# Memory keys and values of a streaming encoder as three one-pass products: a prediction and its test

## The chip, the cores and the metric

The kernel runs on one core of a Trainium2 chip. The metric is the device time of one execution in microseconds (us). TensorE (PE) multiplies matrices and turns tiles, VectorE (DVE) and ScalarE (ACT) move and combine data, GpSimd (POOL) does small vector work, SyncE (SP) issues most of the weight transfers. Each engine works through its own instructions in order and waits on semaphores for the others.

## The reference

One inference step of a two-layer encoder runs over 384 tokens (256 of a prompt, 128 of eight samples) with 1024 features. For this change the following lines of a layer matter; the memory of 256 tokens is the same in both layers, its weights are not:

```python
qa, ka, va, qb, kb, vb, gb, ca, cb = jnp.split(h @ w_in, splits, axis=-1)   # 2816 columns
o_c = silu(layer_norm(depthwise_conv31(ca * sigmoid(cb))))                  # 31 taps
mk, mv = mem_prompt @ wx_k[l], mem_prompt @ wx_v[l]      # (256, 1024) each, also outputs
y = concat(band_attention, retention, o_c) @ w_out
xp = xp + cross_attention(rms_norm(xp), mk, mv, wx_q[l], wx_o[l])
```

All data are fp32, and all the keys and values computed are outputs as well.

## The kernel before, in words

A layer begins with a mixing stage: the input projection in six chunks of columns, the memory keys, band attention, retention and convolution, the memory values, and the output projection. Cross attention and a feed-forward part follow. The order of the work on each engine is written out by hand, and a list of PSUM jobs gives each result its bank and the engine that empties it.

**Two ways to multiply.** Most products are already made of one-pass fp32r matmuls. A weight slab of 4 x 128 rows by 512 columns (1 MB) comes into one of four ring slots. ScalarE copies it to its *high part* (`mix_high`, L967, instruction L975), which is rounded to fp32r. VectorE writes the difference over the slab as its *low part* (`mix_low`, L977, instruction L980). TensorE then makes high x high, high x low and low x high (`matmul3`, L1162 to L1166). The memory keys and values are the exception: they multiply the raw fp32 slabs of `wx_k` and `wx_v` by the raw turned memory (`product`, L1115, matmul L1126, and L1546 for the last values). The compiler makes two recorded matmuls of each such fp32 one.

**The slabs.** In a layer the mixing stage takes twelve slabs of `w_in` (numbers 0 to 11; 10 and 11 are 256 columns wide), four of `wx_k` (here K0 to K3), two of cached keys, two of `wx_v` (V0, V1), two of cached values, two more of `wx_v` (V2, V3) and four of `w_out` (O0 to O3). SyncE loads a slab when TensorE has read the one four places before it. A *half* below is the work of one slab for the memory: 4 rows of blocks by 2 token tiles.

**The taps.** VectorE makes the convolution in 62 taps (two groups of channels with 31 taps each). A tap is two instructions, L2368 for the prompt and L2370 for the samples. Low parts 7 to 11 stand at fixed places among the taps, in the table `between` (L2352): 11 stands before tap 48.

**Beside them.** POOL turns the retention queries and keys by their angle (L2680 to L2686) while VectorE is at its taps. The memory itself is turned once (L1323, in layer 0), ScalarE copies it into `memT`, and both layers read it. The keys (`mk`) lie in the arena where the attention scores are written later. So VectorE waits at L2382 for the transfer of the keys to DRAM before it writes scores (L2387).

**Late in the stage.** VectorE makes the decayed queries (L2453), then the low parts of the sample values (L2460), then three rounds of group norm (L2466 to L2479), each waiting for a reciprocal root from POOL (L2725, L2727). POOL's masked keys (L2718) stand before its first root. VectorE then updates the retention state (L2482), and after that it splits O0 and O1. TensorE makes the values of the second 512 columns in two halves (L1546) around the state products and two turned tiles.

Of the kernel before, what the change touches and what calls it, by code (L numbers as in the profile page):

```python
# [24 lines left out]
P = 128  # L25
# [6 lines left out]
NT = 3  # L32
# [101 lines left out]
def psum_jobs():  # L134
# [39 lines left out]
    for l in range(DEPTH):  # L174
# [9 lines left out]
        for c in range(2, len(IN_CHUNKS)):  # L184
            if l == 0 and c in (3, 4):
                for j in (2 * c - 6, 2 * c - 5):
                    one(("memT", j), "a")
# [217 lines left out]
def hybrid_encoder(nc, a, o, scratch):  # L405
# [13 lines left out]
    with ExitStack() as ctx:  # L419
# [20 lines left out]
        memT = memT_[:, :].rearrange("p (k n) -> p k n", k=KC)  # L440
        mem_kv = sb("mem_kv", 4 * D)
# [70 lines left out]
        svals = ktA.rearrange("p n b k -> p (n b k)")[:, BH * BV:BH * BV + 512]  # L512
        cw = cut(m.take(2 * 32), b=2)
# [28 lines left out]
        mem_kv_r = nc.alloc_sbuf_tensor_at("mem_kv_low_parts", [P, 4 * D], F32R, offset=mem_kv_at)  # L542
        ring_r = nc.alloc_sbuf_tensor_at("ring_low_parts", [P, R * SLAB], F32R, offset=ring_at)
# [33 lines left out]
        slots3 = [at0 + j * SLAB for j in range(3)]  # L577
        mix_high_at = [slots3[m % 3] for m in range(2 * len(IN_CHUNKS) + 2)] + [2 * NT * D, 2 * NT * D - SLAB]
# [44 lines left out]
        s_mopart = sem("mix_result_high_part_ready")  # L623
        s_relr = sem("rel_rows_in")
# [331 lines left out]
        MIX = 2 * len(IN_CHUNKS)  # L956
        MIX_SLABS = [[s for s, sl in enumerate(SLABS) if sl[0] in ("w_in", "w_out") and sl[2][0] == l] for l in range(DEPTH)]
        PER_LAYER = len(MIX_SLABS[0])

        def mix_parts(l, m):  # L960

            s = MIX_SLABS[l][m]
            w, at_ = 4 * SLABS[s][2][4], (s % R) * SLAB
            high = arena_r[:, mix_high_at[m]:mix_high_at[m] + w]
            return ring[:, at_:at_ + w], high, ring_r[:, at_:at_ + w]

        def mix_high(act, l, m):  # L967
# [3 lines left out]
            if MIX <= m < MIX + 2:  # L971
                wait_filled(act, "nsS", l, BH - 1)
            elif 3 <= m < MIX:
                wait_filled(act, *SLABS[MIX_SLABS[l][m - 3]][3])
# [92 lines left out]
        def _(pe):  # L1067
# [47 lines left out]
            def product(key, name, left, groups, w, tiles, c, ready=None):  # L1115

                for g, (k0, nk) in enumerate(groups):
                    wt = slab(name)[:, 0:nk * w].rearrange("p (k n) -> p k n", k=nk)
                    for t in range(tiles):
                        if g == 0:  # L1120
                            begin(*key, c, t)
                        out = bank[BANK[key + (c, t)][0]]
# [1676 lines left out]
```

## Time and profile before

| what | value |
|---|---|
| median of three runs | 1627.33 us (1624.29 to 1632.05) |
| the profiled execution | 1628.31 us, span 1626.2 us |
| mean granted TensorE clock | 0.971 |
| busy: TensorE, VectorE, ScalarE, POOL | 94%, 62%, 46%, 10% of the span |
| chain that ended last: TensorE, VectorE, DMA | 83%, 8%, 5% |

Busy shares are averages over a mixing stage in which engines wait for one another and feed-forward parts in which TensorE hardly ever waits. What a change in the mixing stage is worth has to be read there: the two stages run from about 16 to 250 us (layer 0) and from about 680 to 915 us (layer 1). A row of the timeline gives start, duration, engine, line, instruction, output<-inputs, shapes and count. In brackets behind it stands how long the engine had been idle and what ended that. Matmuls overlap, so their pace is read from starts and not from durations.

### The profile page before, as it was taken

Reading aid. Unit: us, or ns where it says so; the run is one execution under the profiler, and the core shown is the slowest. Engines: PE = TensorE matmul, PEld = TensorE weight load, DVE = VectorE, ACT = ScalarE, POOL = GpSimd, SP = SyncE. Lnnn points to the kernel's source line nnn. Section 1 sums busy time; section 2 is a strip of 40 time slices with the busy share of each in tenths; the row PEclk is TensorE's granted clock in tenths of the full one; section 3 lists DMA queues with packets and bytes.
Section 4 is the critical chain, followed back from the end, with each engine's and each line's share of the span. In section 5 each row is a group of like instructions: output and inputs, shape, how many; then the busy total and the mean of one; then the engine's idle time right before and its main releaser. Section 6 shows DMA issues by size and latency. Waiting matters only on the chain.

```text
span 1626.2 us, 21416 instructions
## 1 busy us (share of the span) xinstructions
PE 1521.2 (94%) x7995; PEld 1255.6 (77%) x7995; DVE 1003.3 (62%) x1304; ACT 740.0 (46%) x897; POOL 164.8 (10%) x270
## 2 busy tenths in 40 slices
PE   5989999987999999899999998959999999999996
PEld 4875677856998899688657786758888888888885
DVE  3592654454333334339546434457999999999996
ACT  3423433533333233242254244226777677676763
POOL 2361200000000000132402000000000000000001
PEclk9999999998999999999999999959999999999998
DMA  6826454473434334252554537279999999999992
GB/s 230 241 95 200 156 165 141 153 295 125 135 111 149 106 103 139 103 158 93 175 180 138 204 123 283 78 274 321 338 343 354 354 330 346 340 367 342 336 340 92
DMA packets 176576, 347.72 MB, mean 214 GB/s; under 512 B 7114, under 2 KB 48348, under 8 KB 176240
## 3 DMA queue, kind: packets, MB, share of 16 engines
q1 hardware_dynamic: 162224, 316.17, 56.2%
q0 software_dynamic: 5936, 19.92, 3.7%
q10 hardware_dynamic: 8352, 10.75, 1.9%
q8 instruction: 44, 0.72, 0.2%
q14 instruction: 20, 0.16, 0.0%
HBM read 335.20 MB, written 13.48 MB: 214 GB/s over the span
## 4 chain that ended last, share of the span: by engine, by line
PE 83%; DVE 8%; DMA 5%; ACT 2%; issue 1%; POOL 1%; SPq 0%; DVEq 0%; ACTq 0%; POOLq 0%
PE bank L1164 21%; PE bank L1166 21%; PE bank L1165 21%; PE bank L1126 5%; PE bank L1090 5%; DVE arena L2368 2%; DMA ring<-in_cache_mem_v 2%; PE bank L1546 2%; DVE arena L2370 1%; DVE ring_low_parts L980 1%; DMA out_new_mem_k_prompt<-arena 1%; PE bank L1657 1%; PE bank L1684 1%; PE bank L1613 1%; PE bank L1298 1%; PE bank L1299 1%
## 5 line engine op out<-in xcount | busy, mean ns | idle before, releaser
L1164 PE MATMUL bank<-arena_parts,features_parts 128*128 128x512 f32 (+2 forms) x1056 | 406.8, 385 | 18.6 <-DVE ring_low_parts L980 10.6
L1166 PE MATMUL bank<-arena_parts 128*128 128x512 f32 (+1 forms) x928 | 359.7, 388 | 0.0
L810 ACT ACTIVATE arena_parts<-ring 128x2048 fp32r<-128x2048 f32 (+1 forms) x116 | 199.3, 1756 | 120.6 <-PE bank L1166 120.6
L1165 PE MATMUL bank<-ring_low_parts,features_parts 128*128 128x512 f32 (+2 forms) x664 | 250.3, 377 | 0.0
L1164 PEld LDWEIGHTS bank<-arena_parts,features_parts 128*128 128x128 f32 x1056 | 201.5, 191 | 56.3 <-issue 12.7
L1165 PE MATMUL bank<-arena_parts 128*128 128x384 f32 (+1 forms) x594 | 213.8, 360 | 0.0
L1166 PEld LDWEIGHTS bank<-arena_parts 128*128 128x128 f32 x928 | 176.8, 190 | 35.9
L1754 ACT ACTIVATE arena<-bank 128x512 f32<-128x512 f32 (+3 forms) x160 | 85.5, 568 | 215.8 <-PE bank L1166 125.1
L1166 PE MATMUL bank<-arena_parts,features_parts 128*128 128x512 f32 (+1 forms) x480 | 179.1, 373 | 0.0
L815 DVE TENSOR_TENSOR ring_low_parts<-ring,arena_parts 128x2048 fp32r<-128x2048 f32 (+1 forms) x80 | 164.2, 2085 | 9.1 <-ACT arena_parts L810 9.1
L815 DVE TENSOR_TENSOR arena_parts<-ring,arena_parts 128x2048 fp32r<-128x2048 f32 (+1 forms) x36 | 75.7, 2113 | 133.3 <-ACT arena_parts L810 133.3
L1165 PEld LDWEIGHTS bank<-ring_low_parts,features_parts 128*128 128x128 f32 x664 | 127.6, 192 | 19.2
L1164 PE MATMUL bank<-arena_parts 128*128 128x512 f32 x352 | 141.4, 402 | 0.0
L1164 PE MATMUL bank<-features_parts,arena_parts 128*128 128x384 f32 x352 | 119.9, 341 | 9.5 <-DVE arena_parts L815 9.5
L815 DVE TENSOR_TENSOR arena_parts<-arena,arena_parts 128x2048 fp32r<-128x2048 f32 (+1 forms) x60 | 125.3, 2105 | 0.0
L1165 PEld LDWEIGHTS bank<-arena_parts 128*128 128x128 f32 x594 | 113.1, 190 | 9.2
L1165 PE MATMUL bank<-arena_parts,features_parts 128*128 128x512 f32 (+1 forms) x312 | 119.8, 384 | 0.0
L1166 PE MATMUL bank<-features_parts,arena_parts 128*128 128x384 f32 x352 | 119.4, 339 | 0.0
L1090 PE MATMUL bank<-consts,arena 128*128 128x128 f32 (+1 forms) x576 | 79.5, 284 | 37.3 <-DVE arena L2193 16.9
L1090 PEld LDWEIGHTS bank<-consts,arena 128*128 128x128 f32 (+1 forms) x576 | 68.3, 146 | 51.1 <-issue 22.0
L810 ACT ACTIVATE arena_parts<-arena 128x2048 fp32r<-128x2048 f32 (+1 forms) x60 | 104.9, 1766 | 0.0
L1166 PEld LDWEIGHTS bank<-arena_parts,features_parts 128*128 128x128 f32 x480 | 90.7, 189 | 12.9
(298 smaller groups left out, 2209.1 us busy)
## 6 DMA issues: line engine op xcount, KB each, us to landing
ring<-in_w_in SPq DMA_DIRECT2D x20, 1024.0 KB, 7.6
ring<-in_moe_w_gate SPq DMA_DIRECT2D x20, 1024.0 KB, 7.2
ring<-in_moe_w_up SPq DMA_DIRECT2D x20, 1024.0 KB, 8.8
mem_kv<-in_moe_w_gate SPq DMA_DIRECT2D x20, 1024.0 KB, 8.0
arena<-in_moe_w_up SPq DMA_DIRECT2D x20, 1024.0 KB, 8.3
arena<-in_moe_w_down SPq DMA_DIRECT2D x20, 1024.0 KB, 5.1
ring<-in_cache_mem_k SPq DMA_DIRECT2D x16, 1024.0 KB, 7.7
ring<-in_cache_mem_v SPq DMA_DIRECT2D x16, 1024.0 KB, 7.4
```

The costliest lines, as they stand in the source:

```text
L810: nc.scalar.activation(self.part(s, 0), self.raw(s), ACT.Copy).then_inc(self.high, 1)
L815: nc.vector.tensor_tensor(self.part(s, 1), self.raw(s), self.part(s, 0).bitcast(F32), ALU.subtract).then_inc(self.split["v"], 1)
L980: nc.vector.tensor_tensor(low, raw, high.bitcast(F32), ALU.subtract).then_inc(s_msplit, 1)
L1090: return nc.tensor.transpose(out, src, ident[0:src.shape[0], 0:src.shape[0]])
L1126: ins = nc.tensor.matmul(out[:, 0:w], left(k, t), wt[:, k - k0, :], start=(g == 0 and k == k0), stop=(g == len(groups) - 1 and k == k0 + n ...
L1164: nc.tensor.matmul(out, left[0], right[0], start=start, stop=False)
L1165: nc.tensor.matmul(out, left[0], right[1], start=False, stop=False)
L1166: return nc.tensor.matmul(out, left[1], right[0], start=False, stop=stop)
L1298: nc.tensor.matmul(b[:, :], ST[:, t, :], Y[0][:, 0, c * 512:(c + 1) * 512], start=True, stop=False)
L1546: ins = nc.tensor.matmul(b[:, :], memT[:, k, t * P:(t + 1) * P], wt[:, k - 4 * g, :], start=(k == 0), stop=(k == KC - 1))
L1754: st.emptied(A(out, in_, ACT.Copy), *key)
L2368: st.did(V.scalar_tensor_tensor(outp, inp, wj, outp, ALU.mult, ALU.add))
```

## The change

Keys and values are now made of the same three one-pass products as the other projections. `product` and L1546 go, and `memory_half` calls `matmul3`.

- The memory is turned in both layers (it was in layer 0 alone), and it is loaded twice. ScalarE copies the turned memory to its high part, in the space where the values go later. VectorE writes the low part over `memT` before tap 44.
- The slabs K0 to K3 and V0 to V3 are split like the others. The high parts get places of their own, in the arena and in the space of the features.
- Low part 11 moves from tap 48 to tap 42; K0 stands before tap 47 and K1 before tap 54. K2 and K3 come right behind the last tap. V0 and V1 stand among the sample scores, V2 between the decayed queries and the sample values' low parts, V3 behind the state update. O0 comes one place later than before.
- ScalarE copies the kept high part of the memory elsewhere before the first values overwrite it, for the last values.

```diff
@@ VectorE, among and behind the taps
-                between = {12: 7, 17: 8, 30: 9, 35: 10, 48: 11}
+                between = {12: 7, 17: 8, 30: 9, 35: 10, 42: 11, 47: KEYS, 54: KEYS + 1}
...
+                        if k * CW + j == 44:
+                            dve.wait_ge(s_mpart, l + 1)
+                            V.tensor_tensor(memT_parts[1], memT, memT_parts[0].bitcast(F32), ALU.subtract).then_inc(s_mlow, 1)
...
+                mix_low(dve, l, KEYS + 2)
+                mix_low(dve, l, KEYS + 3)
...
+                    if r >= 2:
+                        mix_low(dve, l, VALUES + r - 2)
...
+                mix_low(dve, l, VALUES + 2)
                 dve.wait_ge(s_mopart, 8 * l + 2)
...
-                mix_low(dve, l, MIX)
+                mix_low(dve, l, VALUES + 3)
                 for k in range(2):
                     turned(k, ("ocT", l, k), 6 + k)
+                mix_low(dve, l, MIX)
                 mix_low(dve, l, MIX + 1)
@@ TensorE
+            def memory_half(key, l, c, g, left):
+
+                wt = mix_slab(l, (KEYS if key == "mk" else VALUES) + 2 * c + g)
+                for t in range(2):
+                    b = begin(key, l, c, t) if g == 0 else bank[BANK[key, l, c, t][0]]
+                    for k in range(4 * g, 4 * g + 4):
+                        ins = matmul3(b[:, :], [q[:, k, t * P:(t + 1) * P] for q in left], [q[:, k - 4 * g, :] for q in wt],
+                                      k == 0, k == KC - 1)
+                    if g:
+                        end(ins, key, l, c, t)
...
-                    if l == 0 and c in (3, 4):
-                        pe.wait_ge(s_mem, 16)
+                    if c in (3, 4):
+                        pe.wait_ge(s_mem, 16 * (l + 1))
...
+                pe.wait_ge(s_mlow, l + 1)
                 for c in range(2):
-                    product(("mk", l), "wx_k", lambda k, t: memT[:, k, t * P:(t + 1) * P], halves, 512, 2, c,)
+                    for g in range(2):
+                        memory_half("mk", l, c, g, memT_parts)
@@ ScalarE
+                    if c == 4:
+                        wait_emptied(act, "memT", l, 3)
+                        A(memT_parts[0], memT, ACT.Copy).then_inc(s_mpart, 1)
+                        mix_high(act, l, KEYS - 1)
...
+                    if n in (5, 7):
+                        mix_high(act, l, VALUES + (n == 7))
...
+                wait_filled(act, "yc", l, NT - 1)
+                A(memT_high_kept, memT_parts[0].bitcast(F32), ACT.Copy).then_inc(s_mkept, 1)
+                act.wait_ge(s_mkept, l + 1)
+                wait_filled(act, "mv", l, 0, 1)
```

VectorE among the taps, before: part 10 at row 87 and part 11 at row 114, with nothing but taps (L2368, L2370) between them and behind them.

```order
87 L980 TENSOR_TENSOR ring_low_parts<-ring,arena_parts 128x1024
88 L2368 SCALAR_TENSOR_TENSOR arena<-arena 128x256
89 L2370 SCALAR_TENSOR_TENSOR arena<-arena 128x128
...
112 L2368 SCALAR_TENSOR_TENSOR arena<-arena 128x256
113 L2370 SCALAR_TENSOR_TENSOR arena<-arena 128x128
114 L980 TENSOR_TENSOR ring_low_parts<-ring,arena_parts 128x1024
115 L2368 SCALAR_TENSOR_TENSOR arena<-arena 128x256
```

The same place with the change (L998 is now the low part, L2389 and L2391 the taps): part 11 at row 102, the memory's low part at row 107, K0 at 114, K1 at 129, K2 and K3 at 146.

```order
102 L998 TENSOR_TENSOR ring_low_parts<-ring,arena_parts 128x1024
103 L2389 SCALAR_TENSOR_TENSOR arena<-arena 128x256
...
107 L2378 TENSOR_TENSOR memT_parts<-memT,mem_kv_low_parts 128x2048
108 L2389 SCALAR_TENSOR_TENSOR arena<-arena 128x256
...
114 L998 TENSOR_TENSOR ring_low_parts<-ring,arena_parts 128x2048
115 L2389 SCALAR_TENSOR_TENSOR arena<-arena 128x256
...
129 L998 TENSOR_TENSOR ring_low_parts<-ring,arena_parts 128x2048
...
145 L2391 SCALAR_TENSOR_TENSOR arena<-arena 128x128
146 L998 TENSOR_TENSOR ring_low_parts<-ring,arena_parts 128x2048 x2
```

So three instructions of full width now stand ahead of the last tap and two behind it, and part 11 comes six taps earlier.

VectorE late in the stage, before: decayed queries (191), low parts of the sample values (192), then the norm rounds; further down the state update (205), O0 (206), the turned convolution (207), O1 (208).

```order
191 L2453 TENSOR_TENSOR arena<-arena,consts 64x4x16 x8
192 L2460 TENSOR_TENSOR arena_parts<-bank,features_parts 64x128 x4
193 L2466 BN_STATS bnst<-bank 128x6 x4
...
205 L2482 SCALAR_TENSOR_TENSOR arena<-arena,bank 128x4x128 x4
206 L980 TENSOR_TENSOR ring_low_parts<-ring,arena_parts 128x2048
207 L2490 TENSOR_TENSOR arena_parts<-bank,features_parts 128x384 x2
208 L980 TENSOR_TENSOR ring_low_parts<-ring,arena_parts 128x2048
```

The same place with the change:

```order
197 L2478 TENSOR_TENSOR arena<-arena,consts 64x4x16 x8
198 L998 TENSOR_TENSOR ring_low_parts<-ring,features_parts 128x2048
199 L2486 TENSOR_TENSOR arena_parts<-bank,features_parts 64x128 x4
200 L2492 BN_STATS bnst<-bank 128x6 x4
...
212 L2508 SCALAR_TENSOR_TENSOR arena<-arena,bank 128x4x128 x4
213 L998 TENSOR_TENSOR ring_low_parts<-ring,arena_parts 128x2048
214 L2516 TENSOR_TENSOR arena_parts<-bank,features_parts 128x384 x2
215 L998 TENSOR_TENSOR ring_low_parts<-ring,arena_parts 128x2048 x2
```

V2 (row 198) stands between the decayed queries and the sample values, V3 (row 213) takes the place of O0, and O0 and O1 (row 215) follow together.

## Rows read from the trace of the kernel before

**Rows 1.** The page: the chain that ended last, by engine.

```profile
PE 83%; DVE 8%; DMA 5%; ACT 2%; issue 1%; POOL 1%; SPq 0%; DVEq 0%; ACTq 0%; POOLq 0%
```

**Rows 2.** The chain in order of time: start us, us, what.

```profile
124.22 27.48 PE bank L1126 x64
...
152.35 8.13 DMA out_new_mem_k_prompt<-arena
...
787.58 27.48 PE bank L1126 x64
```

**Rows 3.** Timeline of TensorE, input projection of layer 0.

```profile
59.65 0.39 PE L1164 MATMUL bank<-arena_parts,features_parts 128*128 128x512 f32 x1
...
66.45 0.39 PE L1164 MATMUL bank<-arena_parts,features_parts 128*128 128x512 f32 x1
...
117.57 0.58 PE L1164 MATMUL bank<-arena_parts,features_parts 128*128 128x256 f32 x1 [5.38 <-DVE ring_low_parts L980]
```

**Rows 4.** Timeline of VectorE among the taps, both layers.

```profile
116.30 1.21 DVE L980 TENSOR_TENSOR ring_low_parts<-ring,arena_parts 128x1024 fp32r<-128x1024 f32 x1
...
126.72 0.47 DVE L2368 SCALAR_TENSOR_TENSOR arena<-arena 128x256 f32<-128x256 f32 x1
...
127.37 0.68 DVE L2376 TENSOR_TENSOR rel_p<-rel_p,consts 128x512 f32<-128x512 f32 x1
...
759.13 2.29 DVE L980 TENSOR_TENSOR ring_low_parts<-ring,arena_parts 128x2048 fp32r<-128x2048 f32 x1
...
793.41 0.68 DVE L2376 TENSOR_TENSOR rel_p<-rel_p,consts 128x512 f32<-128x512 f32 x1
```

**Rows 5.** VectorE's instructions by form: line, shapes, count; busy us, mean ns; idle before.

```profile
L980 DVE TENSOR_TENSOR ring_low_parts<-ring,arena_parts 128x2048 fp32r<-128x2048 f32 x28 | 64.1, 2289 | 47.0 <-ACT arena_parts L975 47.0
```

**Rows 6.** Timeline of ScalarE: a high part in layer 1.

```profile
757.18 1.91 ACT L975 ACTIVATE arena_parts<-ring 128x2048 fp32r<-128x2048 f32 x1
```

**Rows 7.** Busy time by stretch, layer 0; behind the engines the granted clock.

```profile
117.60:120.00 2.40, 2.40 (x11) 2.40 (x12) 2.40 (x6) 0.00 (x0) 1.14 (x2) 0.50 0.03 7
120.00:124.00 4.00, 4.00 (x27) 4.00 (x26) 4.00 (x13) 0.77 (x2) 0.00 (x0) 0.71 0.53 173
```

**Rows 8.** Timeline of TensorE after two short waits, layer 0 and layer 1.

```profile
161.06 1.09 PE L1090 MATMUL bank<-consts,ring 128*128 128x128 f32 x8 [1.89 <-DVE arena L2387]
162.40 0.86 PE L1404 MATMUL bank<-arena 128*32 128x256 f32 x16 [0.25 <-ACT arena L1754]
...
824.33 1.09 PE L1090 MATMUL bank<-consts,ring 128*128 128x128 f32 x8 [1.80 <-DVE arena L2387]
825.67 1.51 PE L1404 MATMUL bank<-arena 128*32 128x256 f32 x16 [0.25 <-ACT arena L1754]
```

**Rows 9.** Timeline of POOL: an operation beside a low part; masked keys and root.

```profile
765.48 0.50 POOL L2686 TENSOR_TENSOR arena<-arena 128x128 f32<-128x128 f32 x1
766.06 1.33 POOL L2680 TENSOR_TENSOR arena<-arena,consts 128x128 f32<-128x128 f32 x1
...
193.97 4.04 POOL L2718 TENSOR_TENSOR arena<-arena,consts 128x512 f32<-128x512 f32 x4 [2.16 <-DVE arena L2453]
198.29 0.24 POOL L2725 TENSOR_SCALAR rstd<-bnag 128x4 f32<-128x4 f32 x1 [0.28 <-DVE bnag L2469]
```

**Rows 10.** Timeline of VectorE, beside and behind these.

```profile
765.59 1.48 DVE L980 TENSOR_TENSOR ring_low_parts<-ring,arena_parts 128x1024 fp32r<-128x1024 f32 x1
...
173.70 0.20 DVE L2403 RECIPROCAL small<-small 128x8 f32<-128x8 f32 x1 [2.77 <-ACT arena L1897]
...
191.92 1.97 DVE L2453 TENSOR_TENSOR arena<-arena,consts 64x64 f32<-64x64 f32 x8 [0.50 <-POOL arena L2714]
...
211.49 0.68 DVE L2482 SCALAR_TENSOR_TENSOR arena<-arena,bank 128x512 f32<-128x512 f32 x1
```

**Rows 11.** Timeline of TensorE: turned tiles ahead of and behind the last memory values.

```profile
214.43 0.82 PE L1090 MATMUL bank<-consts,arena 128*128 128x128 f32 x6
...
221.95 1.73 PE L1090 MATMUL bank<-consts,arena 128*128 128x128 f32 x12
```

More of the change, by code:

```diff
@@ L954, in sample_values @@
             return out
-        MIX = 2 * len(IN_CHUNKS)
-        MIX_SLABS = [[s for s, sl in enumerate(SLABS) if sl[0] in ("w_in", "w_out") and sl[2][0] == l] for l in range(DEPTH)]
+        KEYS = 2 * len(IN_CHUNKS)
+        VALUES, MIX = KEYS + 4, KEYS + 8
+        MIX_SLABS = [[s for s, sl in enumerate(SLABS) if sl[0] in ("w_in", "wx_k", "wx_v", "w_out") and sl[2][0] == l]
+                     for l in range(DEPTH)]
         PER_LAYER = len(MIX_SLABS[0])
@@ L963, in mix_parts @@
             w, at_ = 4 * SLABS[s][2][4], (s % R) * SLAB
-            high = arena_r[:, mix_high_at[m]:mix_high_at[m] + w]
-            return ring[:, at_:at_ + w], high, ring_r[:, at_:at_ + w]
+            where, high_at = mix_high_at[m]
+            return ring[:, at_:at_ + w], where[:, high_at:high_at + w], ring_r[:, at_:at_ + w]
         def mix_high(act, l, m):
@@ L1113, in mix_product @@
                             end(ins, *key, c, t)
[L1115 to L1122, printed above, removed]
-                        for k in range(k0, k0 + nk):
-                            if ready:
-                                ready(k, t)
-                            ins = nc.tensor.matmul(out[:, 0:w], left(k, t), wt[:, k - k0, :],
-                                                   start=(g == 0 and k == k0),
-                                                   stop=(g == len(groups) - 1 and k == k0 + nk - 1))
-                        if g == len(groups) - 1:
-                            end(ins, *key, c, t)
-            halves = [(0, 4), (4, 4)]
+            halves = [(0, 4), (4, 4)]
+            def memory_half(key, l, c, g, left):
[7 more added lines that the diff above has]
+                        end(ins, key, l, c, t)
             def first_chunk(key, l, w, n):
@@ L1426, in _ @@
                     end(ins, "yc", l, t)
-                memory_values(0)
+                for g in range(2):
+                    memory_half("mv", l, 0, g, memT_parts)
                 for h in range(AH):
@@ L1540, in _ @@
                 sample_state(0)
+                pe.wait_ge(s_mkept, l + 1)
                 for g in range(2):
-                    wt = slab("wx_v").rearrange("p (k n) -> p k n", k=4)
-                    for t in range(2):
-                        b = begin("mv", l, 1, t) if g == 0 else bank[BANK["mv", l, 1, t][0]]
-                        for k in range(4 * g, 4 * g + 4):
-                            ins = nc.tensor.matmul(b[:, :], memT[:, k, t * P:(t + 1) * P], wt[:, k - 4 * g, :],
-                                                   start=(k == 0), stop=(k == KC - 1))
-                        if g:
-                            end(ins, "mv", l, 1, t)
+                    memory_half("mv", l, 1, g, [memT_high_kept, memT_parts[1]])
                     if g == 0:
```

56 lines of the change are left out of this document (36 added, 20 removed).

## The prediction

> **What bounds the kernel now.** I read the page's chain first: TensorE holds 83% of it, VectorE 8%, DMA 5% [rows 1]. This share is an average, so I followed the chain in order of time to the place of the change. There the products of the memory keys stand in it once in each layer with 27.48 us, from 124.22 to 151.70 and from 787.58 to 815.06, and behind them the keys' transfer of 8.13 us that VectorE waits for before it writes scores [rows 2]. So the keys bound their stage. Ahead of them VectorE bounds: part 11 holds TensorE for 5.38 us at 117.57 [rows 3], and the last tap ends only at 127.37, when the fp32 products already run [rows 4]. The question is who ends last once the keys need split slabs.
>
> **What TensorE saves.** The 27.48 us are four halves of eight blocks each, so a half takes 6.87 us now [rows 2]. In the input projection ten steps of three one-pass matmuls of 512 columns lie between 59.65 and 66.45 [rows 3], 0.2267 us each. A half then needs 24 of them, 5.44 us, and saves 1.43 us. There are 16 halves in all, which makes 22.9 us where TensorE is the bound. Against this layer 1 turns the memory again, two groups of eight tiles at 1.09 us [rows 8].
>
> **What VectorE and ScalarE get.** A low part of full width takes 2.289 us [rows 5], a high part 1.91 us [rows 6]. VectorE gets nine low parts in a layer (memory, K0 to K3, V0 to V3), 20.6 us. ScalarE gets nine high parts and the kept copy, 19.1 us; they stand ahead of the low parts on an engine that is busy 46% of the span, and I cost them at nothing, apart from the two ahead of the softmax (below).
>
> **Stage one, to the end of the keys.** The last two low parts stand behind the last tap, and TensorE can multiply K2 and K3 only after them. Four low parts lie in VectorE's row up to and with K2: 4 x 2.29 = 9.16 us. Two halves follow, 10.88 us.
>
> - Layer 0: 127.37 [rows 4] + 9.16 + 10.88 = 147.41, against 151.70 [rows 2]: 4.3 us earlier. The stall of 5.38 us goes, since part 11 comes six taps sooner, but what TensorE wins by that it waits away before K0, K1 and K2.
> - Layer 1: 793.41 [rows 4] + 9.16 + 10.88 = 813.45, and about 1.0 more: the turns push TensorE back by 1.09 us for a group, so slab 9's high part, which begins at 757.18 [rows 6] and ends just ahead of its low part at 759.13 [rows 4], comes later, and the taps behind it. That gives 814.5 against 815.06: 0.6 us earlier.
>
> Bounds: if the turns cost the taps nothing, 1.0 us better. If each low part takes 1.48 us for 1.21 for half the width, as one did beside POOL [rows 10, 4], up to 0.3 us worse for each. The second load of the memory is a transfer of 1 MB that nothing waits for until late in the projection; I cost it at nothing, and uncovered it would be about the 8.13 us of the keys' transfer [rows 2], also 1 MB. The wait for the memory's low part stands ahead of the keys alone. The keys' transfer itself does not change.
>
> **Stage two, from the scores to the output projection.**
>
> - V0's and V1's high parts (3.82 us) stand ahead of ScalarE's exponentials. VectorE already waits 2.77 us for ScalarE there [rows 10]. Two halves in between save 2.85 us on TensorE. Bounds are -0.4 and +1.5 us a layer; I take 0, as both waits are about as long as what is added.
> - V2's low part comes at 191.92 + 1.97 = 193.89 [rows 10], just when POOL begins its masked keys (193.97, 4.04 us [rows 9]). Both read two inputs from SBUF. Where such a low part ran at 765.59 [rows 10], POOL's operation at 766.06 took 1.33 us and its neighbour 0.50 us [rows 9]: POOL stood until the low part was over. So POOL's keys run from 196.18 to 200.22, and the first root, at 198.29 before [rows 9], comes 1.9 us later. VectorE's norm rounds wait for it. The other end is 0: POOL goes on, and VectorE's 2.29 us fall into its wait for the sample values. I take 1.9, by the row of the direct neighbour.
> - V3's low part stands behind the four state updates: 211.49 [rows 10] + 1.9 + 4 x 0.68 + 2.29 = 218.4, then its half, 5.44: 223.8. Before, the half was over at 221.95 [rows 11]. So the output projection comes 1.9 us later in each layer, though both halves are shorter; without POOL's delay it would be even.
>
> The Trainium skill has a rule on this pair (SBUF — State Buffer, "Who interferes with whom"): a VectorE instruction with two SBUF inputs contends with a GpSimd instruction that reads SBUF, and the second to issue blocks fully. The 1.33 us against 0.50 us agree. By it V2's low part, which issues first, costs 1.9 us a layer; without it nothing.
>
> **What TensorE's clock does.** TensorE now waits where it did not. The work ahead of the last half ended at 214.43 + 0.82 before [rows 11]; with a first half shorter by 1.43 us and a delay of 0 to 1.9 us it ends at 213.8 to 215.7, and TensorE is idle for 2.7 to 4.6 us before V3's half. In the trace a wait of 5.38 us [rows 3] was followed by granted clocks of 0.50 for 2.40 us and 0.71 for 4.00 us, the first being the lower of the two levels, 1.2 for 2.4 GHz [rows 7]. After 1.89 us the next group ran at full pace (0.86 us), after 1.80 us the same group took 1.51 us [rows 8]. So a wait near 2 us may go either way, and one of 3 to 5 us probably ends in a fall. Its price from those rows is 2.40 x 0.50 + 4.00 x 0.29 = 2.4 us. I take it once in each layer, before V3's half. Before K2's half there is a wait too: K1's low part ends about eight taps of 0.65 us [rows 4] before K2's begins, so at 134.24 - 5.2 = 129.0; its half is over at 134.5, and K2's low part at 136.53. That is 2.0 us, the undecided length, and I take no fall.
>
> **The sum.** -4.3 - 0.6 + 2 x 1.9 + 2 x 2.4 = +3.7 us. The profiled execution took 1628.31 us, which gives 1632.0; it lies 0.98 us above the median of the runs, 1627.33, so I predict 1631.0 us. About half a per cent, 8 us, is what a measurement of this kernel can tell from no change; the forecast lies inside it.
>
> **The rivals.**
>
> - *TensorE is the bound everywhere, the low parts are hidden.* For it speak the chain's 83%. Then 22.9 - 2.2 = 20.7 us are won: 1606.6. Against it: low parts that nothing covers, K2 and K3 behind the taps and V3 behind the state. Chance 0.10.
> - *POOL is not held and the clock does not fall.* Then only stage one counts: -4.9 us, 1622.4. For it speaks that VectorE waits for the sample values at just that place, and that one wait of 1.89 us had no fall. Chance 0.25.
> - *Slower: the clock falls before K2's half as well, in both layers.* It decides from a wait of about 2 us. Price 2 x 2.4 us more: +8.5, 1635.8. For it speaks the wait of 1.80 us that was followed by the slow group, against it the one of 1.89 us. Chance 0.28. The Trainium skill describes the pattern (TensorE: Matmul & The Clock Gate, "HAM oscillation — how this bites in real kernels"): bursts of matmuls with a wait ahead of each restart at the low clock every time. The two rows do not decide it here.
> - The forecast has the remaining 0.37. That the change does not do what it says is not a case of its own: the order of instructions shows the split slabs at their places.
>
> **How the numbers follow.** Faster by more than 0.5% means under 1619.2: all of the first rival and a third of the second (highs and turns at their good ends), 0.18. Slower by more than 0.5% means over 1635.5: two thirds of the third and a fifth of the forecast, 0.26. The rest, 0.56, is the same. The range leaves out most of the first rival and the far end of the third (low parts at 1.48 for 1.21, the softmax 1.5 us later in both layers: about 1642), so 1617 to 1642. The likeliest case's own range is 1627 to 1636.
>
> **What would show it.** In the changed kernel's profile:
>
> - The keys' matmuls at 0.68 us for three, so a half in about 5.4 us.
> - VectorE without a pause from part 11 to K3, the last tap ending near 134.2 and in layer 1 near 801; the keys over near 147.4 and 814.5. If they end earlier, VectorE's taps were not the bound.
> - TensorE idle before the halves of K0, K1 or K2, with the granted clock at about 1.00 behind it; a clock near 0.5 there is the third rival.
> - POOL's first masked-keys operation drawn out beside V2's low part, the first root 1.9 us later against the scores; if not, the second rival.
> - TensorE idle for 3 to 5 us before V3's half, with a lower clock behind it, and the output projection 1.9 to 4.3 us later against the scores.
>
> The prediction is wrong if the waits before the softmax do not take up the two high parts, or if TensorE's order lets it do other work where I see it idle.

## The result

The changed kernel takes 1638.12 us (median of 20 runs, 1629.45 to 1642.66), the kernel before 1627.28 us beside it (20 runs). The ratio is 1.0056, with a 95% interval of 1.0043 to 1.0068. A second set of 12 runs gave 1637.82 us and 1.0062 (1.0043 to 1.0081). So the change makes the kernel slower by about 9 us by this ratio, and by 10.8 us by the two medians: about the half per cent that a measurement of this kernel can tell from no change. The forecast was 1631 us, the same within 0.5%. It lay 7 us too low, and the measured time fell to the side that had 0.26: inside the stated range of 1617 to 1642 us, above the likeliest case's own, 1627 to 1636 us.

The page of the profile after, for the execution that took 1641.89 us: first the busy time of each engine, then the chain that ended last.

```profile
PE 1514.7 (92%) x8139; PEld 1286.9 (78%) x8139; DVE 1044.8 (64%) x1322; ACT 779.1 (48%) x921; POOL 186.0 (11%) x270
...
PE 78%; DVE 11%; DMA 4%; ACT 2%; POOL 2%; issue 1%; SPq 0%; DVEq 0%; ACTq 0%; POOLq 0%
```

Against [rows 1] TensorE's share of the chain has gone from 83% to 78%, VectorE's from 8% to 11% and POOL's from 1% to 2%. Most of what TensorE gave up has gone to these two.

Where the time lies is best read by cutting each execution at places that every kernel has: the first scores on VectorE (`rel_p` into the arena), the first matmul of the output projection, the group of six turned tiles in layer 1's input projection, and the end. Each number below is the difference of two starts in the timelines. Of the changed kernel three executions were profiled (1641.89, 1632.56 and 1637.04 us); their mean, 1637.2, is near the median.

| us | to scores, layer 0 | to output projection | to turned tiles, layer 1 | to scores, layer 1 | to output projection | to the end |
|---|---|---|---|---|---|---|
| before | 160.58 | 62.86 | 488.12 | 112.29 | 64.37 | 737.98 |
| after, first profile | 161.63 | 66.59 | 489.60 | 111.83 | 67.96 | 741.98 |
| after, second | 162.39 | 66.68 | 486.21 | 111.76 | 65.31 | 737.55 |
| after, third | 162.85 | 67.65 | 489.60 | 111.50 | 65.75 | 737.65 |
| after, mean less before | +1.7 | +4.1 | +0.4 | -0.6 | +2.0 | +1.1 |
| the forecast | -4.3 | +4.3 | 0 | -0.6 | +4.3 | 0 |

Read against the forecast, one column is far off: the way to the scores of layer 0. It was to be 4.3 us shorter and is 1.7 us longer. The way to layer 1's output projection was to be 4.3 us longer and is 2.0.

VectorE in that stretch after the change: start, duration, line, shapes. L2389 and L2391 are the taps, L998 the low parts of K1 and, in the last row, of K2 and K3.

```profile
125.51 2.28 DVE L998 TENSOR_TENSOR ring_low_parts<-ring,arena_parts 128x2048 fp32r<-128x2048 f32 x1
127.71 1.52 DVE L2389 SCALAR_TENSOR_TENSOR arena<-arena 128x256 f32<-128x256 f32 x1
129.16 1.38 DVE L2391 SCALAR_TENSOR_TENSOR arena<-arena 128x128 f32<-128x128 f32 x1
130.46 1.51 DVE L2389 SCALAR_TENSOR_TENSOR arena<-arena 128x256 f32<-128x256 f32 x1
131.89 0.34 DVE L2391 SCALAR_TENSOR_TENSOR arena<-arena 128x128 f32<-128x128 f32 x1
...
136.10 4.48 DVE L998 TENSOR_TENSOR ring_low_parts<-ring,arena_parts 128x2048 fp32r<-128x2048 f32 x2
```

POOL at the same time (its gain multiplications, L2700 in the kernel before), then TensorE at K2's half with the wait in brackets, and the chain at the keys' transfer:

```profile
125.26 6.42 POOL L2727 TENSOR_TENSOR arena<-arena,bc_gn 128x512 f32<-128x512 f32 x3 [2.65 <-ACT arena L1889]
...
138.44 0.50 PE L1176 MATMUL bank<-arena_parts,mem_kv_low_parts 128*128 128x512 f32 x1 [4.82 <-DVE ring_low_parts L998]
...
151.88 9.66 DMA out_new_mem_k_prompt<-arena
```

Three instructions of taps that lie beside POOL take 1.45, 1.30 and 1.43 us from start to start, 4.18 us in all; alone, by the taps behind them, they take 0.40, 0.26 and 0.40, 1.06 us, so 3.1 us more. TensorE meanwhile waits 4.82 us. Behind that wait its clock is low, as it was in K0's half too; a row gives a stretch, its length, the busy time of TensorE, its weight loads, VectorE, ScalarE and POOL (with the number of instructions), and behind them the granted clock, the DMA share and GB/s:

```profile
120.00:124.00 4.00, 4.00 (x10) 3.13 (x11) 4.00 (x10) 3.48 (x5) 2.53 (x5) 0.50 0.62 217
...
138.40:142.20 3.80, 3.76 (x10) 2.95 (x11) 3.39 (x3) 0.00 (x0) 0.00 (x0) 0.56 0.00 1
140.00:148.00 8.00, 8.00 (x32) 6.52 (x31) 1.79 (x3) 0.00 (x0) 0.00 (x0) 0.86 0.00 0
```

Late in the stage it went as forecast. POOL's masked keys and first root, VectorE's V2 low part, state updates and V3 low part, and TensorE at V3's half and at the output projection:

```profile
195.31 2.29 DVE L998 TENSOR_TENSOR ring_low_parts<-ring,features_parts 128x2048 fp32r<-128x2048 f32 x1
...
195.36 6.15 POOL L2745 TENSOR_TENSOR arena<-arena,consts 128x512 f32<-128x512 f32 x4 [2.16 <-DVE arena L2478]
201.60 0.24 POOL L2752 TENSOR_SCALAR rstd<-bnag 128x4 f32<-128x4 f32 x1
...
214.79 2.48 DVE L2508 SCALAR_TENSOR_TENSOR arena<-arena,bank 128x512 f32<-128x512 f32 x4
217.19 2.29 DVE L998 TENSOR_TENSOR ring_low_parts<-ring,arena_parts 128x2048 fp32r<-128x2048 f32 x1
...
219.52 0.50 PE L1176 MATMUL bank<-arena_parts 128*128 128x512 f32 x1 [3.45 <-DVE ring_low_parts L998]
...
228.22 0.47 PE L1176 MATMUL bank<-arena_parts,features_parts 128*128 128x512 f32 x1
```

The masked keys took 4.04 us before [rows 9] and 6.15 now: POOL stood while V2's low part ran. V3's low part has nothing beside it on TensorE, which waits 3.45 us.

### The profile page after: what moved, and what is told of

Same layout as the page of the kernel before. It is cut to its first block, busy times and chain, and to the rows that moved or that the text cites. A ratio compares the mean times of both kernels' runs of the same rounds, so it can differ in the third digit from the quotient of the medians.

```text
span 1639.6 us, 21767 instructions
## 1 busy us (share of the span) xinstructions
PE 1514.7 (92%) x8139; PEld 1286.9 (78%) x8139; DVE 1044.8 (64%) x1322; ACT 779.1 (48%) x921; POOL 186.0 (11%) x270
## 4 chain that ended last, share of the span: by engine, by line
PE 78%; DVE 11%; DMA 4%; ACT 2%; POOL 2%; issue 1%; SPq 0%; DVEq 0%; ACTq 0%; POOLq 0%
PE bank L1176 23%; PE bank L1178 22%; PE bank L1177 22%; PE bank L1108 5%; DVE arena L2389 2%; DVE ring_low_parts L998 2%; DVE arena L2391 2%; DMA ring<-in_cache_mem_v 2%; DMA out_new_mem_k_prompt<-arena 1%; PE bank L1662 1%; PE bank L1689 1%; PE bank L1618 1%; PE bank L1310 1%; PE bank L1311 1%; POOL arena L2745 1%
## 5 line engine op out<-in xcount | busy, mean ns | idle before, releaser
L821 ACT ACTIVATE arena_parts<-ring 128x2048 fp32r<-128x2048 f32 (+1 forms) x116 | 199.3, 1756 | 120.8 <-PE bank L1178 120.7
L1176 PEld LDWEIGHTS bank<-arena_parts,features_parts 128*128 128x128 f32 x1056 | 200.6, 190 | 50.4 <-issue 12.8
L826 DVE TENSOR_TENSOR ring_low_parts<-ring,arena_parts 128x2048 fp32r<-128x2048 f32 (+1 forms) x80 | 164.2, 2084 | 9.0 <-ACT arena_parts L821 9.0
L1176 PE MATMUL bank<-arena_parts 128*128 128x512 f32 x368 | 149.6, 407 | 6.9 <-DVE ring_low_parts L998 6.9
L1176 PE MATMUL bank<-features_parts,arena_parts 128*128 128x384 f32 (+1 forms) x368 | 126.4, 344 | 9.5 <-DVE arena_parts L826 9.5
L998 DVE TENSOR_TENSOR ring_low_parts<-ring,arena_parts 128x2048 fp32r<-128x2048 f32 (+1 forms) x44 | 97.0, 2213 | 44.5 <-ACT arena_parts L993 44.5
L1178 PE MATMUL bank<-features_parts,arena_parts 128*128 128x384 f32 x352 | 119.5, 339 | 0.0
L1108 PE MATMUL bank<-consts,arena 128*128 128x128 f32 (+1 forms) x592 | 83.5, 285 | 37.5 <-DVE arena L2211 16.9
L993 ACT ACTIVATE arena_parts<-ring 128x2048 fp32r<-128x2048 f32 (+1 forms) x44 | 80.4, 1834 | 57.5 <-PE bank L1178 26.7
```

Of the source, the lines that this page charges most:

```text
L821: nc.scalar.activation(self.part(s, 0), self.raw(s), ACT.Copy).then_inc(self.high, 1)
L826: nc.vector.tensor_tensor(self.part(s, 1), self.raw(s), self.part(s, 0).bitcast(F32), ALU.subtract).then_inc(self.split["v"], 1)
L993: nc.scalar.activation(high, raw, ACT.Copy).then_inc(s_mhigh, 1)
L998: nc.vector.tensor_tensor(low, raw, high.bitcast(F32), ALU.subtract).then_inc(s_msplit, 1)
L1108: return nc.tensor.transpose(out, src, ident[0:src.shape[0], 0:src.shape[0]])
L1176: nc.tensor.matmul(out, left[0], right[0], start=start, stop=False)
```

## The experiments

The kernels ran with 12 runs each beside the kernel before, the last two of the table below with 7 and 6. Times are medians; the columns are those of the table above.

| kernel | median us | to scores, layer 0 | to output projection | to turned tiles, layer 1 | to scores, layer 1 | to output projection | to the end |
|---|---|---|---|---|---|---|---|
| POOL's gains later | 1628.43 | 157.56 | 65.02 | 488.38 | 111.58 | 65.70 | 737.26 |
| V2 earlier | 1629.87 | 163.35 | 64.88 | 485.29 | 111.99 | 65.18 | 737.11 |
| V3 earlier | 1631.51 | 162.96 | 64.97 | 485.27 | 111.59 | 65.44 | 737.07 |
| keys among the taps | 1625.45 | 156.09 | 64.98 | 488.35 | 107.95 | 65.71 | 737.22 |
| waits filled | 1626.47 | 159.58 | 63.85 | 485.22 | 111.84 | 65.27 | 737.34 |
| V3's wait filled, layer 1 | 1631.65 | 160.75 | 66.60 | 489.81 | 111.92 | 65.40 | 741.22 |
| layer 0's waits filled | 1628.82 | 158.40 | 65.06 | 488.04 | 111.78 | 65.24 | 737.88 |
| before, part 11 earlier | 1619.11 | 152.03 | 62.85 | 488.18 | 111.74 | 64.43 | 737.97 |
| all moves together | 1608.66 | 150.97 | 62.81 | 485.83 | 107.94 | 62.25 | 737.10 |

**POOL's gains later.**

```diff
                 st.did(G.memset(qblk, 0.0))
                 pool.wait_ge(s_bc, 48 * (l + 1))
+                pool.wait_ge(s_msplit, PER_LAYER * l + KEYS + 4)
```

> One wait added to the changed kernel: POOL starts its gain multiplications only when VectorE has split K3. Theory: in layer 0 of the changed kernel three of the last taps took 1.45, 1.30 and 1.45 us beside POOL's 6.42 us group instead of 0.40, 0.27 and 0.40, which put K2's low part 3.1 us later. So the last tap then ends near 133.0 instead of 136.1, the wait before K2's half falls from 4.82 to about 1.7 us, and the keys end near 148 (near 146 if the clock also keeps its level there). Layer 1 does not move, since POOL's group there met no more than the low parts. Total 3 to 5 us below the changed kernel, about 1634. Rival (VectorE's load as such, POOL meets it anyway): the taps run alone, but K3's low part is held up by as much, and the keys end at 151 again.

TensorE at K2's half, and the granted clock behind it:

```profile
136.10 0.50 PE L1176 MATMUL bank<-arena_parts,mem_kv_low_parts 128*128 128x512 f32 x1 [1.74 <-DVE ring_low_parts L998]
...
138.40:142.20 3.80, 3.80 (x19) 3.14 (x18) 1.05 (x2) 0.00 (x0) 3.80 (x3) 1.00 0.28 89
```

The wait is 1.74 us as the theory said, the clock stays at its upper level, and the scores come 4.7 us earlier than in the changed kernel's mean. The rival falls. In one move the mechanism is shown: POOL against the last taps, and the clock behind the longer wait. The median fell further than the 3 to 5 us expected, by 9.7; the scores of layer 0 account for 4.7 of them. The ratio to the kernel before is 1.0016 (1.0001 to 1.0031).

**V2 earlier.**

```diff
+                mix_low(dve, l, VALUES + 2)
                 for odd in range(2):
                     wait_filled(dve, "aS", l, odd)
...
-                mix_low(dve, l, VALUES + 2)
                 dve.wait_ge(s_mopart, 8 * l + 2)
```

> The changed kernel with V2's low part three places earlier on VectorE, ahead of the sample scores' decay instead of behind the decayed queries. Theory: it held POOL's masked keys (6.15 us instead of 4.04) and the first root. They go back to about 4.05 us; the decayed queries come about 0.9 us later, since 1.3 of 2.2 us fall into VectorE's waits; the first root comes about 1.2 us earlier, and the output projection 1.2 us earlier in each layer, total 2 to 3 us less. Rival (POOL is not on the path, VectorE's row is): the group gets shorter, but the state update stays where it is or comes 0.9 us later, total 0 to +2.

POOL's masked keys and root, then TensorE at V3's half:

```profile
197.80 4.05 POOL L2745 TENSOR_TENSOR arena<-arena,consts 128x512 f32<-128x512 f32 x4 [2.88 <-DVE arena L2479]
201.93 0.24 POOL L2752 TENSOR_SCALAR rstd<-bnag 128x4 f32<-128x4 f32 x1
...
219.85 0.79 PE L1176 MATMUL bank<-arena_parts 128*128 128x512 f32 x1 [3.04 <-DVE ring_low_parts L998]
```

The masked keys are back at 4.05 us. From the scores to the root it is 201.93 - 163.35 = 38.58 us, against 201.60 - 161.63 = 39.97: 1.4 us less for 1.2 expected. POOL was on the path. The median, 1629.87 us, again fell further than expected (2 to 3 us).

**V3 earlier.**

```diff
+                mix_low(dve, l, VALUES + 3)
                 for h in range(BH):
                     wait_filled(dve, "nsS", l, h)
...
-                mix_low(dve, l, VALUES + 3)
                 for k in range(2):
                     turned(k, ("ocT", l, k), 6 + k)
```

> The changed kernel with V3's low part ahead of the four state updates instead of behind them. Theory: nothing covers the low part and the four updates (2.4 us) ahead of V3's half; so the half begins 2.4 us earlier, TensorE's wait falls from 3.45 to about 1.0 us, and if the clock then keeps its level, the slow stretch behind it (2.4 to 3 us) goes as well: the output projection comes 4.5 to 5.5 us earlier in each layer, total about 9 to 11 us less, near the time of the kernel before. Rival (the low clock there comes from elsewhere, or the path runs over the state and its transfers): 2.4 us less in a layer at most, or nothing.

TensorE ahead of V3's half: three turned tiles, three more with a new wait, the half.

```profile
216.43 0.49 PE L1108 MATMUL bank<-consts,arena 128*128 128x128 f32 x3
219.03 0.90 PE L1108 MATMUL bank<-consts,arena 128*128 128x128 f32 x3 [2.11 <-DVE arena L2509]
219.59 0.78 PE L1176 MATMUL bank<-arena_parts 128*128 128x512 f32 x1
```

This expectation was wrong. The half comes only 1.3 us earlier against the scores (219.59 - 162.96 = 56.63 us, for 219.52 - 161.63 = 57.89). The wait did not shrink to 1.0 us; it moved. The second turned tile of the convolution goes into a PSUM bank that the first state update (L2509 here) empties, and that update now stands behind V3's low part. The 0.78 us of the half's first matmul show the low clock again (granted 0.50 from 219.59 to 222.20). Of the rival's bound, 2.4 us a layer, about half came; the median fell by 6.6 us.

**Keys among the taps.**

```diff
-                between = {..., 42: 11, 47: KEYS, 54: KEYS + 1}
+                between = {..., 42: 11, 45: KEYS, 48: KEYS + 1, 53: KEYS + 2, 58: KEYS + 3}
...
-                mix_low(dve, l, KEYS + 2)
-                mix_low(dve, l, KEYS + 3)
```

> The changed kernel with the keys' low parts all among the taps: K0 before tap 45, K1 before 48, K2 before 53, K3 before 58, none behind the last tap. Theory: the taps stand on the keys' path only because K2 and K3 are placed behind them; their high parts are there at 120.2 and 123.1 us. Then K0's to K3's low parts end near 118, 123, 128 and 133 in layer 0, TensorE waits under 1 us before each half, and the keys end near 138 instead of 151.3; in layer 1 near 815.5 instead of 820.8. Total 13 + 5 = 18 us less, about 1620. Rival (what follows is bound otherwise: the convolution's end, the cached keys' loads, the keys' transfer): keys end as early, but the scores begin at most 3 to 6 us earlier in a layer.

POOL, two taps ahead of K2's low part, and TensorE at K2's half:

```profile
126.32 4.31 POOL L2725 TENSOR_TENSOR arena<-arena,bc_gn 128x512 f32<-128x512 f32 x3 [0.93 <-ACT arena L1889]
...
126.71 1.38 DVE L2391 SCALAR_TENSOR_TENSOR arena<-arena 128x128 f32<-128x128 f32 x1
128.01 1.50 DVE L2389 SCALAR_TENSOR_TENSOR arena<-arena 128x256 f32<-128x256 f32 x1
...
133.03 0.50 PE L1176 MATMUL bank<-arena_parts,mem_kv_low_parts 128*128 128x512 f32 x1 [3.55 <-DVE ring_low_parts L998]
```

Right in direction, too large in size. The scores come 6.2 us earlier in layer 0 (13 expected) and 3.8 in layer 1 (5 expected). POOL met the taps here as well, since the move left it where it was. The rival named about the right range for layer 0, but not the reason.

**The changed kernel again, and its waits filled.** The first of these is unaltered. In the second TensorE gets matmuls ahead of two halves whose result nobody reads:

```diff
             def memory_half(key, l, c, g, left):
+                if (key, c, g) in (("mk", 1, 0), ("mv", 1, 1)):
+                    spare = bank[BANK[key, l, c, 0][0] + 2] if g else begin(key, l, c, 0)
+                    for _ in range(13 if g else (4 if l else 18)):
+                        nc.tensor.matmul(spare[:, :], left[1][:, 0, 0:P], left[0][:, 0:2, :]..., start=True, stop=True)
```

> The changed kernel once more, unaltered, beside the other kernels on this chip. Theory: in its profile the feed-forward and cross-attention parts, which the change does not touch, took 4 to 5 us more than in the four kernels above (742.0 against 737.1 to 737.3 us behind the last output projection); this is chance of a run, so the median comes out some us under 1638, between 1631 and 1637, still above every one of the four. Rival: these parts belong to the kernel; 1638 again.

> The changed kernel with extra matmuls that nobody reads, put on TensorE into its waits before K2's half (18 of 512 columns in layer 0, 4 in layer 1: 4.1 and 0.9 us) and before V3's half (13: 2.9 us, in both layers). No other engine's row changes. Theory: the low clock behind these waits is part of the loss. With the waits filled the granted clock stays at 1.00 in K2's and V3's halves; where they ran low before, 2 to 3 us a place come back: median 3 to 7 us below the unaltered kernel and a narrower spread of its runs. Rival (the clock falls all the same, or its halves are hidden): no change, or up to 1 us more where a fill overruns its wait.

The unaltered kernel gave 1637.82 us: the rival was right, and 1638 belongs to the kernel and not to one set of runs. With the fills TensorE at K2's half in layer 0 (L1140 are the extra matmuls), and the clock in K2's and V3's halves:

```profile
134.57 4.24 PE L1140 MATMUL bank<-mem_kv_low_parts,memT_parts 128*128 128x512 f32 x18
...
139.53 0.50 PE L1180 MATMUL bank<-arena_parts,mem_kv_low_parts 128*128 128x512 f32 x1 [0.72 <-DVE ring_low_parts L998]
...
139.50:143.00 3.50, 3.47 (x15) 2.89 (x16) 3.38 (x3) 0.00 (x0) 0.00 (x0) 1.00 0.04 12
216.30:220.00 3.70, 3.65 (x16) 3.02 (x17) 3.70 (x4) 1.31 (x2) 0.00 (x0) 1.00 0.00 0
```

More work on TensorE, and the kernel is faster: 1626.47 us, ratio 1.0002 (0.9988 to 1.0015). No low part came sooner; K2's came about 1 us later than in the first profile after. K2's and K3's halves took 11.2 us (139.53 to the start of the transfer at 151.38, less 0.6 for the copy ahead of it) and not 12.8, and in V3's half the clock's loss is gone: 3.1 us less before the output projection of layer 0, 1.1 in layer 1, against the means after. The scores of layer 0 come 2.7 us earlier, but 1.7 of that is the keys' transfer, which took 8.11 us here. These make 6.9 us; the median fell by 11, more than the 3 to 7 expected. The other 4 to 5 us lie in the stretches that nothing here touches (485.22 for 488.47 us, 737.34 for 739.06).

**Which wait matters.** The changed kernel's 32 runs are spread unevenly: eight lie at 1629.0 to 1633.4 us and the others at 1635.7 to 1644.4. I took them for two groups. Two kernels with part of the fills, and a third profile of the unaltered one, were to find the place.

> The changed kernel with one fill alone: 13 unread matmuls before V3's half in layer 1. Its runs lie in two groups, some near 1630 and most near 1639; the profile of one near 1642 shows a low clock behind V3's wait in layer 1 (2.7 us) and, behind the last output projection, longer waits for the cached values with another fall of the clock (4.4 us), the profile of one near 1632 neither. Theory (the fall before V3's half in layer 1 sets off the second): with the wait filled all runs lie in the lower group, median 1629 to 1631. Rival (the later waits come of something else): 1634 to 1636 at best, with runs still near 1640.

> The changed kernel with the fills of layer 0 alone: 18 unread matmuls before K2's half, 13 before V3's. Theory: they give back what the clock takes there, 2 to 2.8 us before the scores and 2.8 to 3.2 us before the output projection of layer 0, about 5.5 us in all, and leave the two groups of runs, since these come of layer 1: median about 1632.5, spread as before. Rival (the groups are set by when layer 1 begins, thus by layer 0): the upper group disappears here too, median 1627 to 1629.

> The unaltered changed kernel for one more profile. Theory: the time behind the last output projection goes with the clock behind V3's wait in layer 1: 742 us if V3's half there runs at the low clock, 737.5 us if not. Rival: the two come apart.

My theory fell. With V3's wait in layer 1 filled the median is 1631.65 us, near what was expected, but the profiled run, the longest of the twelve (1637.88 us), still took 741.22 us behind the last output projection. TensorE there, at the cached values of the cross attention, in the changed kernel's first profile (top) and in its third (below):

```profile
1026.00 3.38 PE L1662 MATMUL bank<-ring,arena 128*32 128x512 f32 x16 [2.50 <-DMA ring<-in_cache_mem_v]
```

```profile
1022.46 1.92 PE L1662 MATMUL bank<-ring,arena 128*32 128x512 f32 x16 [1.09 <-DMA ring<-in_cache_mem_v]
```

The same 16 matmuls take 3.38 us after a wait of 2.50 and 1.92 after one of 1.09. With the fill they waited 2.27 us although V3's half had kept its clock. So the two do not go together, and the third profile says the same: V3's half in layer 1 ran partly at the low clock there, and the end took 737.65 us. With layer 0's fills alone the median was 1628.82 and no run lay above 1634.65, so the upper group was gone, as the rival said, though layer 1 was not touched. The third profile's 1637.04 us went into other stretches (162.85, 67.65 and 489.60). So the longer runs do not come of one late event; the profiles show several places that are dear in one execution and cheap in the next.

**One part alone, and all moves together.** In the kernel before, part 11 alone moves from tap 48 to tap 42 (`48: 11` becomes `42: 11`). In the other kernel stand POOL's wait, K0 to K3 before taps 45, 48, 52 and 56, V2 earlier, and V3 between the first state update and the second.

> The kernel before with one part of the change alone: low part 11 before tap 42 instead of 48. Theory: TensorE's stall of 5.38 us at 117.57 in layer 0 and the low clock behind it go, and the fp32 products of the keys need no low parts, so they begin and end 5 to 6 us earlier, at about 146; the scores begin 4 to 6 us earlier, layer 1 keeps its time (its stall there was 0.28 us): total 4 to 6 us under the kernel before, about 1622. Rival (TensorE waits the gain away, as the changed kernel does): no change.

> The changed kernel with all the moves: POOL's gains behind K3's low part; K0 to K3 before taps 45, 48, 52 and 56; V2's low part ahead of the sample scores' decay; V3's behind the first of the four state updates (its place ahead of all four made a turned tile wait for the bank that the first update empties). Theory, if the parts add: keys' end in layer 0 near 139, scores 9 to 10 us earlier than in the kernel before minus the longer transfer; layer 1 scores 6 us earlier than before; from the scores to the output projection 63.5 to 64 us in each layer (before: 62.9 and 64.4). Total 1611 to 1617, 10 to 15 us under the kernel before. Rival (the next bound takes the gain: the cached keys' loads or the copies of turned queries ahead of the scores): the scores come at about 155 again, total 1620 or more.

The chain of the kernel before with part 11 moved, at the keys and their transfer:

```profile
115.69 27.48 PE bank L1126 x64
143.82 8.12 DMA out_new_mem_k_prompt<-arena
```

One number in the table `between` gave 1619.11 us, ratio 0.9953 (0.9934 to 0.9973). The keys' products start at 115.69 instead of 124.22 [rows 2], 8.5 us earlier, more than the 4 to 6 expected: the stall of 5.38 us and the low clock behind it, which I had left out of that number. The changed kernel has the same move and loses its whole gain again before the scores.

All moves together: TensorE at K0's half and at V3's, POOL's gains, and the transfer of the keys.

```profile
118.44 0.47 PE L1176 MATMUL bank<-arena_parts,mem_kv_low_parts 128*128 128x512 f32 x1 [1.56 <-issue]
...
206.68 0.50 PE L1176 MATMUL bank<-arena_parts 128*128 128x512 f32 x1 [1.25 <-DVE ring_low_parts L998]
...
134.35 4.14 POOL L2727 TENSOR_TENSOR arena<-arena,bc_gn 128x512 f32<-128x512 f32 x3 [8.83 <-DVE ring_low_parts L998]
...
141.27 9.61 DMA out_new_mem_k_prompt<-arena
```

1608.66 us, ratio 0.9885 (0.9866 to 0.9905). It beats the kernel before, beside it 1627.18 us, by 18.5 us and the one with part 11 moved by 10.5. From 118.44 on TensorE makes all four halves of layer 0's keys without a wait, since every low part is there in time. It was better than expected (1611 to 1617), mostly from the scores to the output projection: 62.8 and 62.25 us where 63.5 to 64 were expected. What the changed kernel lost was not in the products: it was in where the low parts and POOL's gains stood. Of the 18.5 us, though, 8.1 come with part 11's move alone, without the three passes; the three passes' own gain is the 10.5.

## Why the prediction was right or wrong

- **What bounds.** Right: behind the change VectorE's row sets the end of the keys, not TensorE. The first rival (TensorE bound, 1606.6) is far from the changed kernel. That the version with all moves comes within 2 us of it is chance: the rival adds up 20.7 us from the products alone, while 8.1 of that version's 18.5 us come with part 11's move, which needs no three passes. With the low parts covered about half of the 20.7 us, 10.5, was won.
- **Stage one, layer 0: the step that failed.** It gave 147.41 for the end of the keys and scores 4.3 us earlier; in the first profile the scores came at 161.63 instead of 156.3, 5.3 us late. Three terms were mis-sized or missing. K2's low part ended at 138.4 and not 136.53: POOL's gains cost the taps 3.1 us, against which the taps began about 1 us sooner. POOL was weighed only against the low parts, at 0.3 us each (and the low part of 1.21 us used for that had POOL beside it as well, as POOL's L2690 began at 116.30); which of POOL's work falls on the later taps was not asked. The two halves took 12.8 us and not 10.88, as the clock fell before K2. And the keys' transfer, taken as unchanged, took 9.66 us for 8.13. Together 1.9 + 1.9 + 1.5 = 5.3. That the time still lay inside the range is in part luck: this stage came out 6.0 us worse than forecast in the mean of the profiles, and layer 1's late stage 2.3 us better.
- **The wait before K2 in layer 0.** I had 2.0 us there and took no fall; it was 4.82, 4.78 and 4.84 us in the three profiles, always with a low clock behind it. This is the third rival's mechanism. It came in layer 0 only: in layer 1 the waits before K1's and K2's halves were 1.45 and 1.74 us, without a fall. K0's half ran at 0.50 as well, behind a wait of 3.60 us, and that cost nothing: K1's low part ended only at 127.7, when K0's half was over.
- **Stage one, layer 1.** Right: 0.6 us earlier was forecast, 0.6 measured. POOL's group came among the last taps there too, at 804.24, but its first multiplication stood until VectorE's row was through, and the taps kept their pace (rows in the last section).
- **V2 against POOL.** Right, with 1.9 us forecast and 2.1 measured (6.15 for 4.04), and V2 earlier took it back. This agrees with the Trainium skill (SBUF — State Buffer, "Who interferes with whom"): of a VectorE instruction with two SBUF inputs and a GpSimd one that reads SBUF the second waits. The taps read two inputs from SBUF too, and behind K1's low part in layer 0 it was they that stood. In layer 1 the rule does not come out: POOL's first multiplication is recorded from 804.24, and nine instructions of taps that began after it ran ahead of it at their full pace.
- **V3's wait and the clock.** The wait was forecast at 2.7 to 4.6 us and was 3.45. Whether the clock falls behind it was taken as likely, and it is less than certain: in layer 0 it fell in all three profiles after, in layer 1 fully in the first, partly in the third and not in the second; with POOL's gains later it did not fall behind the same 3.45 us in layer 0. In layer 1 the way to the output projection was 3.6 us longer with the full fall and 0.9 without one, so the falls that did not come are about 1.4 of the 2.3 us that are missing there. Most of the rest is POOL's share: the first root came 1.2 us later against the scores in layer 1 (40.09 us behind them for 38.90), and not 1.9.
- **The rest.** I cost the untouched stretches at nothing. On the mean of the profiles they cost 1.5 us, and up to 5.5 in one. What makes an execution dear or cheap there is not settled. In the medians the small edits each won more than their own stretches show (POOL's gains later: 9.7 us, of which 4.7 before the scores of layer 0; V3's wait filled in layer 1 alone: 6.5 us, though the fall there had cost 1.0 us in the mean of the profiles); no mechanism for that was shown.

## What to carry to other kernels

An operation that gets faster on the bound engine by giving work to another is worth what the last of that other engine's pieces leaves of it: place those pieces where their input is ready, not where their reader stands. When a row of instructions is stretched, look at what other engines will now run beside its new end. And in a kernel like this one count a wait of two to five us on TensorE twice, once for itself and once for the chance of a low clock behind it; filling such a wait with idle matmuls can be a quick test of which it is.

## What the runs showed of the hardware

- The same wait of 3.45 us before V3's half was followed by granted clocks of 0.77 and 0.73 in one kernel and 1.00 in another:

```profile
219.40:222.00 2.60, 2.48 (x8) 2.04 (x9) 2.60 (x4) 0.80 (x1) 0.00 (x0) 0.77 0.00 0
222.00:226.00 4.00, 4.00 (x14) 3.16 (x13) 2.80 (x2) 0.60 (x1) 0.00 (x0) 0.73 0.09 31
```

```profile
215.50:219.50 4.00, 3.98 (x17) 3.30 (x18) 4.00 (x4) 1.30 (x2) 0.00 (x0) 1.00 0.00 0
```

  The first two rows are the changed kernel, the last the one with POOL's gains later. The waits just ahead were equal to 0.01 us, and with V3 earlier a wait of 2.11 us was followed by 0.50, so the length of the last wait alone does not decide.
- An instruction of a tap that takes 0.26 to 0.40 us alone took 1.30 to 1.45 us beside POOL's multiplication of 128x512, three of them for three multiplications (alone these take 3.71 us, 1.24 each). But lying beside one another is not enough. In layer 1 of the changed kernel and in the kernel before with part 11 moved (last two rows) POOL's first multiplication began among the taps; it took 9.80 and 7.18 us, and the taps kept their pace:

```profile
804.24 12.29 POOL L2727 TENSOR_TENSOR arena<-arena,bc_gn 128x512 f32<-128x512 f32 x3 [7.15 <-ACT arena L1889]
...
804.56 0.48 DVE L2389 SCALAR_TENSOR_TENSOR arena<-arena 128x256 f32<-128x256 f32 x1
804.96 0.35 DVE L2391 SCALAR_TENSOR_TENSOR arena<-arena 128x128 f32<-128x128 f32 x1
```

```profile
120.57 9.63 POOL L2700 TENSOR_TENSOR arena<-arena,bc_gn 128x512 f32<-128x512 f32 x3 [3.39 <-ACT arena L1879]
...
124.68 0.48 DVE L2368 SCALAR_TENSOR_TENSOR arena<-arena 128x256 f32<-128x256 f32 x1
```

  In layer 0 of the changed kernel POOL's first multiplication had stood beside K1's low part, and the tap behind that was the first to be drawn out. With the keys among the taps, POOL got in between two taps (126.32). What decides is not shown.
- The keys' transfer of 1 MB took 9.5 to 10.0 us in layer 0 of most changed kernels, 8.1 and 8.35 in the two with K2's wait filled there, 8.1 in both versions of the kernel before, and 7.8 to 8.3 in layer 1. Loads of two value slabs run beside it in layer 0. They were issued 3.35 us ahead of it both where it took 9.66 us (148.53) and where it took 8.11 us (148.03, waits filled), so when they start does not set these two apart; the cause stays open.
